# Hybrid decoder layer: the heads' convolutions and gates directly behind each job, ahead of the chunk's work

## The diff under test

In part 4, from step 12 on, `pe_pairs` (the heads' convolutions and gates on TensorE) is called directly behind the job, ahead of the last group's first-part and chunk work, where it was called behind them; `act_pairs` (their evictions, with decays and roots) likewise stands directly behind the job's eviction on ScalarE. VectorE's order, the steps and the buffers stay as they are.

```diff
@@ mix_pe
                     if p == 1 and n in (0, 1):
                         pe_dt_turns(e, w, n)
+                    if p == 4 and n >= HEAD0:
+                        pe_pairs(e, w, n)
                     pe_first(e, w, p - 1, n)
                     if n in POST_N[p]:
                         pe_chunk_post(e, w, p - 1, POST_N[p].index(n), SSQ_N[p].get(n - 2))
...
                     if p == 4 and n >= HEAD0:
-                        pe_pairs(e, w, n)
                         if 0 <= n - DEC_N < 80:
                             pe_decode(e, w, n - DEC_N)
@@ mix_act
                         continue
+                    if p == 4 and n >= HEAD0:
+                        act_pairs(e, w, n)
                     if n in RSTD_N[p]:
                         act_chunk_rstd(e, w, *RSTD_N[p][n])
                     if p and n in EXP_N[p]:
...
                     if p == 4 and n >= HEAD0:
-                        act_pairs(e, w, n)
                         if n - DEC_N == 81:
                             act_samples_square(e, w)
```

## The computation

```python
def mixer(h, ...):
    proj = h @ w_in
    gate_lru, x_lru, z, xbc_raw, dt_raw = split(proj)
    xl, _ = causal_conv(x_lru, conv_lru_w, conv_lru_b, lru_buf)      # 4 taps
    hl, _ = rglru(xl, ...)                                           # 16 heads of 128
    lru_out = rmsnorm(hl * gelu(gate_lru), g_lru_out)
    xbc = silu(causal_conv(xbc_raw, conv_ssd_w, conv_ssd_b, ssd_buf))
    y, _ = ssd_chunked(xs, dt, A, Bm, Cm, ssd_h0, chunk=128)         # 4 groups, 32 heads of 64
    yg = (y + d_skip * xs) * silu(z)
    ssd_out = rmsnorm_by_group(yg) * g_ssd_out
    return concatenate([lru_out, ssd_out]) @ w_out

def rglru(xc, w_a, b_a, w_x, b_x, lam, h0, reset_first):
    r = sigmoid(einsum('blhi,hij->blhj', xh, w_a) + b_a)             # gate 0
    i = sigmoid(einsum('blhi,hij->blhj', xh, w_x) + b_x)             # gate 1
    log_a = -LRU_C * r * softplus(-lam)
    a, mult = exp(log_a), sqrt(-expm1(2.0 * log_a))
    h = scan(h = a * h + mult * i * xc)

out = x + mixer(rmsnorm(x))
out = out + square(relu(rmsnorm(out) @ w_up)) @ w_down               # then the final rmsnorm
```

## Where the time went without the edit

| | |
|---|---|
| median of 3 runs | 2484.03 us |
| runs | 2483.69, 2484.03, 2562.41 us |
| the profiled execution: time / span of its slowest core | 2480.48 / 2478.8 us |
| busy in that span: PE, DVE, ACT, POOL | 94%, 45%, 37%, 11% |
| 715 to 885 us: PE busy, mean granted clock | 134.04 of 170 us, 0.93 |
| 885 to 1265 us: PE busy, mean granted clock | 350.45 of 380 us, 0.98 |

### One profiled run, no edit

The page is one execution under the profiler, slowest core; times in us unless marked ns, Lnnn a source line. Parts: engine busy times, 40 slices in busy tenths (PEclk is TensorE's granted clock), DMA queues, the critical chain, the costliest instruction groups (busy, mean ns, idle before and its releaser), DMA issues.

```text
span 2478.8 us, 42906 instructions; the slowest of 8 cores (2469.7 to 2478.8 us)
## 1 busy us (share of the span) xinstructions
PE 2328.1 (94%) x17248; PEld 1448.0 (58%) x17248; DVE 1119.1 (45%) x1876; ACT 911.5 (37%) x1452; POOL 269.4 (11%) x502
## 2 busy tenths in 40 slices
PE   5999999999997789999999999999999999999996
PEld 3555656555564455555566566666666666666664
DVE  3511755737455657767741374233213311331258
ACT  4543654636545766556654232100110011001133
POOL 1010211101110121111000000000000000000102
PEclk9999999999999899999999999999999999999998
DMA  8223435334442367898656664444444444444533
GB/s 230 88 37 62 85 59 94 65 71 81 70 84 47 56 133 153 176 205 194 164 113 136 129 147 72 69 71 75 69 73 73 68 74 71 70 76 69 91 54 145
DMA packets 163187, 241.60 MB, mean 97 GB/s; under 512 B 34064, under 2 KB 110608, under 8 KB 162992
## 3 DMA queue, kind: packets, MB, share of 16 engines
q0 software_dynamic: 38448, 131.71, 33.4%
q1 hardware_dynamic: 123392, 105.67, 15.5%
q10 hardware_dynamic: 1152, 1.48, 0.2%
HBM read 333.47 MB, written 37.05 MB: 149 GB/s over the span
## 4 chain that ended last, share of the span: by engine, by line
PE 82%; DVE 7%; ACT 7%; issue 3%; DMA 1%; DVEq 0%; ACTq 0%; SPq 0%
PE ps L637 29%; PE ps L1888 19%; PE ps L1906 18%; PE ps L1875 5%; PE ps L614 2%; PE ps L662 2%; PE ps L691 1%; DVE arena L1463 1%; DMA arena<-xp 1%; PE ps L723 1%; ACT arena L1147 1%; PE ps L851 1%; DVE arena L1457 1%; PE ps L1916 1%; ACT L1089 1%
## 5 line engine op out<-in xcount | busy, mean ns | idle before, releaser
L637 PE MATMUL ps<-arena 128*128 128x364 bf16 (+4 forms) x6048 | 987.4, 319 | 10.3 <-DVE arena L1213 5.4
L637 PEld LDWEIGHTS ps<-arena 128*128 128x128 bf16 (+1 forms) x6048 | 579.2, 98 | 357.9 <-issue 40.0
L1888 PE MATMUL ps<-arena 128*128 128x364 bf16 (+1 forms) x3072 | 475.6, 317 | 0.0
L1906 PE MATMUL ps<-arena 128*128 128x364 bf16 x2816 | 435.8, 317 | 0.0
L1888 PEld LDWEIGHTS ps<-arena 128*128 128x128 bf16 x3072 | 300.2, 98 | 174.9 <-issue 0.6
L1906 PEld LDWEIGHTS ps<-arena 128*128 128x128 bf16 x2816 | 274.7, 98 | 160.5
L1954 ACT ACTIVATE arena<-ps 128x728 f32<-128x728 f32 (+1 forms) x128 | 72.9, 622 | 753.2 <-PE ps L1888 753.2
L2014 DVE TENSOR_TENSOR arena<-arena 128x1088 bf16<-128x1088 f32 x64 | 82.6, 1291 | 379.6 <-ACT arena L1954 379.6
L2030 DVE TENSOR_TENSOR arena<-ps,arena 128x728 f32<-128x728 f32 x112 | 79.7, 747 | 249.1 <-PE ps L1906 249.1
L1570 POOL DMA_DIRECT2D arena<-w_in x72 | 39.7, 552 | 839.2 <-PE ps L637 613.2
L1875 PE MATMUL ps<-arena 128*128 128x364 bf16 (+1 forms) x768 | 120.4, 320 | 3.5 <-ACT arena L1112 3.5
(11 more groups left out here) (227 smaller groups left out, 2199.3 us busy)
## 6 DMA issues: line engine op xcount, KB each, us to landing
arena<-w_in POOLq DMA_DIRECT2D x72, 512.0 KB, 6.9
arena<-w_up POOLq DMA_DIRECT2D x64, 512.0 KB, 5.5
arena<-w_down POOLq DMA_DIRECT2D x64, 512.0 KB, 5.5
arena<-ac_dram SPq DMA_DIRECT2D x32, 512.0 KB, 7.9
s_ssd<-arena SPq DMA_DIRECT2D x16, 1024.0 KB, 8.4
arena<-w_out POOLq DMA_DIRECT2D x32, 512.0 KB, 6.4
arena<-xm SPq DMA_DIRECT2D x12, 728.0 KB, 11.1
arena<-xr SPq DMA_DIRECT2D x16, 544.0 KB, 3.7
```

Of the source, the lines that this page charges most:

```text
L637: i = e.matmul(out, lhsT=wt[:, kc, :], rhs=xn[:, kc, c0:c0 + n], start=kc == 0, stop=kc == 15)
L1888: m = e.matmul(bks[:, ti, 0:nt], lhsT=sl[:, kc, :], rhs=hpT[:, kc, t0:t0 + nt], start=kc == 0, stop=kc == 15)
L1906: m = e.matmul(bks[:, ti, 0:nt], lhsT=sl[:, jc, :], rhs=hbuf[:, jc, t0:t0 + nt], start=jc == 0, stop=jc == 15)
```

## A guess before measuring

TensorE was taken to set the pace where chunk and heads overlap, but starved by ScalarE's order. About 16 us back less about 6 us lost gave 10 us: 2484 - 10 = 2474 us, range 2458 to 2489 us.

## On the chip

Run time stayed within half a per cent, down by 0.24%.

The changed kernel takes 2477.01 us (median) against 2483.92 us for the kernel before in the same series; the ratio is 0.9976, 95% interval 0.9966 to 0.9985, which is about 6 us. The profiled execution has a span of 2475.7 us on its slowest core, core 7. Lines of the changed kernel are one or two above those of before (L1147 is now L1148, L1003 is L1004, L1362 is L1364).

The account below looks back on a forecast made before the run.

Parts of the forecast that it names:

- the steps where chunk and heads overlap: Steps 21 to 52 of the heads' part: the change acts only here; later steps have almost nothing left to reorder.
- nothing of this to be lost later: Behind the heads' part: everything is unchanged, so the 10 us gain should reach the kernel's end.
- The clock that less idling might give back: TensorE's granted clock, 0.89 and 0.85 between 760 and 850 us: may rise a little, left inside the range.
- About 16 us of the waits for evictions come back: Between 740 and 860 us: of TensorE's 22.8 us waiting for gate and convolution evictions, about 16 us return.
- the single case: Second gate's matmul at 768.20, idle 4.55 us behind chunk exponentials and squares: with its eviction first, that wait goes.
- The chunk loses about 6 us: Chunk work beside the heads: masks and states come late, so TensorE waits for the chunk about 6 us in all.
- The copy from PSUM: Steps 30 and 48: a chunk's copy now stands behind a gate and two decays, 2.39 us for the two.
- The rival that the chunk's chain would take it all back, 2499 us: Some eight chunks' ScalarE and VectorE chains lengthen 3 to 5 us each: 22.8 us return as waits, plus 15 us.
- what stays: Rest of the 22.8 us eviction waits beyond the 16 us: roots, table loads and VectorE's results, unsized individually.

## Review

### Why the prediction was right in the time and wrong in its terms

**The main cause.** The kernel gained 6 us (ratio 0.9976, 0.9966 to 0.9985) because ScalarE evicts the heads' convolutions and gates before the chunk's exponentials. With ScalarE's order alone changed the ratio was 0.9967 (0.9947 to 0.9988), the whole gain; with TensorE's order alone the kernel was slower, 1.0026 (1.0011 to 1.0040). TensorE's waits from 740 to 915 us fell from 42.7 to 36.9 us on core 0.

**Where and how much: right.** The prediction placed the effect in the steps where chunk and heads overlap, named ScalarE's order as the cause, and expected 10 us and 2474 us within 2458 to 2489 us. It was 2477 us. The range also held the time of the kernel before, so it could not tell a gain from none. From the heads' first convolution to the first decode matmul (the stretch) the eight cores took 188.7 to 189.2 us before and 180.0 to 183.9 us after. The prediction expected nothing of this to be lost later; in the one profiled execution of each kernel the rest took 1552.0 to 1558.2 us before and 1554.0 to 1560.3 us after, so a part of it may have been. The clock that less idling might give back did not come: the mean granted clock of the stretch was 0.92 or 0.93 in both kernels.

**"About 16 us of the waits for evictions come back": wrong.** On core 0 these waits (gates and convolutions that wait for ScalarE) fell from 36.0 to 32.4 us from 740 to 915 us, 3.6 us back; in the stretch of the eight cores it was 3.6 to 6.5 us. On core 0 the gates' waits fell from 18.4 to 14.5 us, the convolutions' stayed at 17.6 and 17.9 us. The step that failed was the single case: a gate that waited 4.55 us behind the chunk's exponentials should wait no more. That gate no longer waited, but the next one, which had not waited before, then waited 3.81 us. A step of ScalarE that holds the chunk's exponentials lasts longer than a job of TensorE (6.3 us with the table loads at both ends here, where a job takes 2.6 us), and order within the step only says which matmul stands behind it: that of the same step or that of the next. With the roots put behind the evictions as well, the same was seen at a convolution: its wait of 4.18 us went, and the next one's grew from 3.46 to 8.46 us.

**"The chunk loses about 6 us": wrong, and it hid the first error.** The chunk's matmuls waited 2.2 us less (6.7 to 4.5 us). The copy from PSUM did come behind a gate and two decays, as predicted: in the trace after, the two decays start at 771.24 and the copy at 773.53, and VectorE idled 1.32 us for it. But the chunk's next matmuls, which need what VectorE makes of it, started at 776.99 without a wait for it, with two jobs in between. Two errors of 12 and 8 us, of opposite sign, left a net of 6 where 10 was said; that they nearly cancelled was luck.

**The rival that the chunk's chain would take it all back, 2499 us: refuted.** It was half right on one engine: with TensorE's matmuls ahead of the chunk's while ScalarE kept its order, the state matmul came late, ScalarE idled 3.02 us at the copy of the state, and the convolution's eviction stood behind that copy. The interval between two convolutions rose there from 3.2 to 6.8 us. Of the 8.6 us that the whole stretch lost on core 0, however, 3.2 us were waiting and 5.4 us slower matmuls, at a granted clock of 0.88 in place of 0.92. In the full change ScalarE no longer puts the copy first.

**What holds the rest.** About half of it is table loads on ScalarE. The prediction named them among what stays, without a size. From 740 to 915 us there are 24, each 1.28 us. With Tanh, Gelu and Sqrt of the heads replaced by Exp all 24 went and the kernel took 2445.62 us, 0.9855 of before (0.9839 to 0.9870): about 30 us more than the change gave. The values are then others, so this is a bound and not a kernel to use, but the activations took as long as before (a gate's eviction 1131 and 1135 ns). On core 0 the stretch became 28.3 us shorter: 18.3 us less idle time of TensorE (36.8 to 18.5) and 10.0 us less matmul time, with the granted clock at 0.98 where it was 0.92. Waits for evictions fell from 32.4 to 12.1 us. With Tanh alone replaced, 21 loads stayed in this part, those behind it rose from 34 to 49, and nothing was gained (1.0004, 0.9995 to 1.0013).

The Trainium skill, "ScalarE: Activation LUTs", section "Table sets: the hidden batching unit", says to batch activations by table set and not by function. Neither of these two runs batches anything, but both are in line with it, since replacing one function of the mixture did not help and replacing all did. Its section "What ACT_TABLE_LOAD costs" gives 1283 ns for the load, as here, and a drain on top that makes 2.66 us for each switch. The latter is not what this trace shows: before a load that starts at 765.63 the last activation ends at 765.61, and the next starts at 766.93, so the switch takes 1.32 us, and the measurement decides.

**What stays open.** That less waiting is the gain rests on the traces of one execution each, though on all eight cores: TensorE's idle time in the stretch fell by 6.0 to 9.4 us. Whether TensorE's new order adds or costs 1 or 2 us once ScalarE has its own was not told apart by the intervals. How much of the 10 us of faster matmuls goes with the loads themselves and how much with any idle time removed was not tried.

### What to carry to other kernels

When an in-order engine has a burst longer than the step of the engine that it serves, moving the served work ahead of the burst frees this step and blocks the next: follow the next wait on the timeline before counting one as gained. Count the table loads in the stretch first, as here they, with the clock that came back without them, held about five times what the order did. Taking out one of several functions that force loads can leave their number as it is, or raise it elsewhere. Of two engines that walk the same list, here the one that evicts decided; reordering the matmuls alone put a producer of the evicting engine's copy behind a matmul that waited for that same engine.

### What was unexpected of the hardware

A table load leaves no gap of its own: 1.28 us, then the next activation 0.01 to 0.02 us after it. Between Tanh and the following Exp there was sometimes a load and sometimes none: none between the gate at 773.57 and the decays at 774.60 in the kernel before, one between the gate at 815.84 and the decays at 818.33. In the second case a Gelu stood between the two gates, in the first none. The rows show the pattern; its cause was not tried.

From the heads' first convolution to the first decode matmul the eight cores take 188.7 to 189.2 us before the change, 180.0 to 183.9 us with it, and 155.5 or 155.6 us without table loads. So the changed kernel's cores differ by up to 3.9 us where those of the two others agree within 0.5 us. Table loads alone do not explain it, as the kernel before has nearly as many (23 from 740 to 915 us on core 0, against 24); the cause was not tried.

TensorE's granted clock changed the time as much as some of the waits did. Without table loads the same 1231 or 1232 matmuls of this part were busy for 137.1 us in place of 147.1 us on core 0 (granted clock 0.98 and 0.92); with TensorE's order alone changed they were busy for 151.6 us (0.88), where 146.2 us (0.92) had been enough before. Between the kernel before and the changed one, with 6.0 us less idle time, it stayed at 0.92 on that core.
